# Second expert pair made fixed, and both sets of expert weights issued during the last projection

## The chip, the cores and the metric

One core of a Trainium2 chip runs the whole program. The metric is the device time in microseconds (us) of one execution; lower is better. Inputs are drawn once from a fixed seed, so the routing of tokens to experts is the same in every run.

## What is computed

One encoder layer for 640 token rows (512 prompt rows and 8 x 16 sample rows) of width 1024: a combined projection, forgetting attention and differential attention, an output projection, cross-attention over 256 memory tokens with its own projection back, and a mixture of experts, each as a pre-norm residual. Only the last part and the projection ahead of it are touched. Cut to that:

```
n  = rmsnorm(h) * g_ffn
g  = argmax(n @ w_group + b_group)               # one of 4 groups
e1, e2 = top 2 of the 8 experts of group g       # softmax gate over n @ w_erouter
h  = h + sum over k: gate_k * (silu(n @ w1[e_k]) * (n @ w3[e_k])) @ w2[e_k]
y  = rmsnorm(h) * g_final
```

There are 32 experts with w1, w3 of 1024 x 512 and w2 of 512 x 1024, all float32: 2 MB each, 6 MB an expert, 192 MB in all. 640 rows with two experts each make 1280 assignments. Evaluating the reference's routing on its inputs gives, for experts 0 to 31, these numbers of rows: 31 49 68 39 75 32 47 67 82 41 62 35 28 44 29 49 17 44 61 46 26 50 48 38 20 19 25 18 21 18 31 20. Only experts 2, 4, 7 and 8 have more than 64.

## The kernel before

Work is staged block by block, with a barrier of all engines behind each. The two stages that matter are `residual_block("rm", ...)`, the projection behind memory attention together with the router's logits, and `moe_block`, the experts.

**Projection.** Ten groups of matmuls (five row tiles, two halves of 512 columns), each as three products of split operands (lines 255 to 257). ScalarE writes the high parts of a tile (`xH`) one tile ahead. When a tile of `hN` is evicted, ScalarE and VectorE normalise it into `xs`, TensorE turns it (L1470) and computes its logits (L1459). SyncE issues the DMAs: router weights, two chunks of expert weights (48 and 49), and then for each tile the store of `hN` (L1444) and of `xs` (L1446), each behind its wait, and last it waits for all these stores before the barrier (L1428).

**Chunks and sets.** Weights move as 2 MB chunks into `ring`, six slots. The six chunks of an expert pair (w1 of both, w3 of both, w2 of both) are a set. Sets of even pairs go to `ring`, those of odd pairs to `ring1`, allocated inside `moe_block`. So pair p+2 takes the buffers of pair p.

**Planning.** VectorE with a few small matmuls counts the rows of each expert, sorts the experts by count, and makes 16 pairs. A pair takes ceil(max count / 64) blocks of 128 rows, 64 for each of its two experts. `FIXED = 2`: experts 0 and 1 are always the first pair, whose weights can so be loaded ahead of the plan. The sorted rest is laid out by `R_PLACE` (L2366), which gives the places 1, 3, 5, ... from the front to the largest and the others to the smallest: the second largest pair stands at 4 where the largest stands at 2, as pairs count from 0 and place 0 is fixed. With the row counts above this gives 18 blocks, in the pairs' order 1 1 2 1 2 and then eleven times 1.

**The expert loop.** SyncE loads chunks 50 to 53, waits for `planned`, loads the set of pair 1 (`load(None, 1)`), and then pair p+2 in a loop: each two chunks wait until `w1_done`, `w3_done` or `w2_done` has reached the last block of pair p. They wait for the last block, so a pair of two blocks holds its buffers for both. GpSimd gathers the 128 rows of the next block (`xg`), TensorE runs for each block w1 and w3 (L1943, 32 matmuls each), the turn of the next block's rows (L1924), the turn of the hidden rows (L1951) and w2 (L1960). Ahead of the first block TensorE issues 5 x 9 warm-up matmuls (L273) and then waits for the first gather. At the end ScalarE has stored all blocks and the results are gathered, combined and normalised.

Of the kernel before, what the change touches and what calls it, by code (L numbers as in the profile page):

```python
# [14 lines left out]
F32 = mybir.dt.float32  # L15
# [8 lines left out]
P = 128  # L24
D = 1024
KT = D // P
# [4 lines left out]
T = 5  # L31
# [23 lines left out]

FIXED = 2

Q_AHEAD = 3


# [16 lines left out]
def build(nc, a):  # L77
# [37 lines left out]
    with top:  # L115
# [71 lines left out]
        def load_chunks(sp, c0, c1):  # L187

            for c in range(c0, c1):
                assert parts(c)  # L190
                if c >= SLOTS:
                    sp.wait_ge(used, c - SLOTS + 1)
                for dst, src in parts(c):
                    sp.dma_start(dst, src).then_inc(landed[c % SLOTS], 16)

        def wait_chunk(pe, c):
# [1197 lines left out]
        def residual_block(tag, xT, hN, c0, chunk_range, gain, load=None, mem=None, rows=None,  # L1394
                           router=None, hrows=None, ahead=None):

# [8 lines left out]
            with ExitStack() as c:  # L1405
                xH = dual(c, tag + "xH", [P, KT, NTOK])
                split = Split(c, tag) if ahead is None else ahead.split
# [10 lines left out]
                written = [sem(c, f"{tag}wr{i}") for i in range(2)] if rows is not None else None  # L1418
                h_kept = sem(c, tag + "hk") if rows is not None else None
                groups = [(t, half) for t in range(T) for half in range(2)]  # L1420
# [7 lines left out]
                with nc.Block() as block:  # L1428
                    @block.sync
                    def _(sp):  # L1430
                        for t in range(nm):
                            sp.dma_start(mem[0][:, t, :], a["mem_prompt"][0, t * P:(t + 1) * P, :]).then_inc(lm[t], 16)
                        if load is not None:
                            for t in range(T):
                                sp.dma_start(hN[:, t, :], load(t)).then_inc(ld[t], 16)
                        if router is not None:
                            with nc.allow_non_contiguous_dma("narrow router"):
                                sp.dma_start(router[:, :, 0:NG], a["w_group"][0].rearrange("(k p) n -> p k n", p=P)).then_inc(rin, 16)
                                sp.dma_start(router[:, :, NG:], a["w_erouter"][0].rearrange("(k p) n -> p k n", p=P)).then_inc(rin, 16)
                        load_chunks(sp, *chunk_range)  # L1440
                        if rows is not None:
                            for t in range(T):
                                sp.wait_ge(ev, 2 * t + 2)
                                sp.dma_start(hrows[t * P:(t + 1) * P, :], hN[:, t, :]).then_inc(h_kept, 16)  # L1444
                                sp.wait_ge(scaled, nm + t + 1)
                                sp.dma_start(rows[t * P:(t + 1) * P, :], xs[:, (nm + t) % 2, :]).then_inc(  # L1446
                                    written[(nm + t) % 2], 16)
                        if rows is not None:
                            for i in range(2):
                                sp.wait_ge(written[i], 16 * ((T + 1 - i) // 2))  # L1450
                            sp.wait_ge(h_kept, 16 * T)

                    @block.tensor
                    def _(pe):
# [20 lines left out]
                        for g, (t, half) in enumerate(groups):  # L1475
                            if half == 0:

                                split.ready(pe, done + 1 if t == 0 else 1)
                            if g >= NBANKS:
                                pe.wait_ge(ev, g - NBANKS + 1)  # L1480
                            for k in range(KT):
                                if g == 0 and k == KT // 2:
                                    split.ready(pe)
                                if t == 0 and (half or k >= done):
                                    split.ready(pe)
                                ins = products(ps[g % NBANKS][:, :], xH[:, k, t * P:(t + 1) * P], xT[:, k, t * P:(t + 1) * P],
                                               slot(c0 + 2 + half)[:, k, :], slot(c0 + half)[:, k, :], k == 0, k == KT - 1)
                            ins.then_inc(mm, 1)
                            if t == 0 and half < nm:
                                turn(half)  # L1490
                            if half == 1 and t:
                                turn(nm + t - 1)
# [8 lines left out]
                    def _(act):  # L1501
# [4 lines left out]
                        for n in range(nj):  # L1506
                            t = n - nm + 1
                            if 0 < t < T:
                                split.high(act, xH[:, :, t * P:(t + 1) * P], xT[:, :, t * P:(t + 1) * P])
                            if n < nm:  # L1510
# [9 lines left out]
                            if n >= 2:  # L1520

                                act.wait_ge(turned, n - 1)
                                if rows is not None:
                                    act.wait_ge(written[n % 2], 16 * (n // 2))
                            nc.scalar.activation(xs[:, n % 2, :], source(n), ACT.Copy, scale=rs[:, n:n + 1]).then_inc(scaled, 1)
                            if nm and n == nm:
                                act.wait_ge(read, nm)
                                for k in (0, KT // 2):
                                    mem[4].high(act, mem[3][:, k:k + KT // 2, :], mem[1][:, k:k + KT // 2, :])

                    @block.vector
                    def _(dve):
# [23 lines left out]
                        for g, (t, half) in enumerate(groups):  # L1556
                            if half == 0 and t + 1 < T:
                                o = (t + 1) * P
                                split.low(dve, xH[:, :, o:o + P], xT[:, :, o:o + P])
                            dve.wait_ge(mm, g + 1)  # L1560
# [10 lines left out]
                            if nm and g in (6, 8):  # L1571
                                k = 2 * (g - 6)
                                mem[4].low(dve, mem[3][:, k:k + KT // 2, :], mem[1][:, k:k + KT // 2, :])
                        read_out(nj - 1)


# [150 lines left out]

        def moe_block(xs, ys, hrows):

            with ExitStack() as c:
                gate = sb(c, "gate", [P, 2, T])
                slots = sb(c, "slots", [P, 2 * T], U32)
                plan = sb(c, "plan", [1, BOUNDS + PAIRS + 1], I32)
                ring1 = sb(c, "ring1", [P, 6, 4096])
                landed1 = [sem(c, f"landed1_{j}") for j in range(6)]
                xg = sb(c, "xg", [P, D])
# [10 lines left out]
                hT = sb(c, "hT", [P, ET, P])  # L1749
                hh = sg  # L1750


# [54 lines left out]
                def w(j, t):  # L1807
                    if t:
                        return ring1[:, j, :].rearrange("p (k n) -> p k n", n=512 if j < 4 else 1024)
                    return slot(W_MOE + j) if j < 4 else slot2(W_MOE + j)  # L1810
# [5 lines left out]
                with nc.Block() as block:  # L1816
                    @block.sync
                    def _(sp):
                        load_chunks(sp, W_MOE + 2, W_MOE + SLOTS)

                        def load(p, t):

                            end = None if p is None else sp.value_load(plan[0:1, bass.ds(p + NBLK, 1)], min_val=1, max_val=NBLK)
                            at = [ORDER + 2 + x if p is None else p * 2 + (ORDER + 4 + x) for x in range(2)]
                            experts = [sp.value_load(plan[0:1, bass.ds(o, 1) if p is not None else slice(o, o + 1)],
                                                     min_val=0, max_val=NE - 1) for o in at]
                            for j in range(6):
                                if j % 2 == 0 and end is not None:
                                    sp.wait_ge((w1_done, w3_done, w2_done)[j // 2], end)
                                src = a["w1" if j < 2 else "w3" if j < 4 else "w2"][0][bass.ds(experts[j % 2], 1)]  # L1830
                                sp.dma_start(w(j, t), src.rearrange("a (p k) n -> p (a k) n", p=P)).then_inc(
                                    (landed, landed1)[t][j], 16)

                        sp.wait_ge(planned, 1)
                        load(None, 1)
                        with sp.Fori(0, PAIRS // 2 - 1) as m:
# [14 lines left out]
                    def _(pool):  # L1851
# [8 lines left out]
                        def gather(q, column):  # L1860
# [6 lines left out]
                                                    bounds_check=bound, oob_is_err=False).then_inc(gathered, 16)  # L1867

                        pool.wait_ge(idx_ready, 1)
                        gather(0, idx[:, 0:1])  # L1870
# [364 lines left out]
        with ExitStack() as c1:  # L2235
# [62 lines left out]
            with ExitStack() as c2:  # L2298
                router = sb(c2, "router", [P, KT, NG + NE])
                residual_block("rm", nT, hN, W_MO, (48, 50), 3, rows=xs, router=router, hrows=hrows,  # L2300
                               ahead=rm_ahead)
        moe_block(xs, ys, hrows)


# [90 lines left out]
```

## Time and profile before

| | us |
|---|---|
| median of 3 runs | 1321.17 (1320.55 to 1324.46) |
| the profiled execution: its own time | 1314.69 |
| the profiled execution: its span | 1312.9 |
| barrier behind the projection, start of planning | 765.2 |
| first expert block starts | 803.1 |
| last expert block ends | 1277.5 |
| TensorE busy in the span | 1122.4 (85%) |
| moved by DMA | 325.80 MB, mean 248 GB/s |

Times in the profile are counted from the start of the span. The profile's second part cuts the span into 40 slices of 33 us; its DMA row shows the mean busy share of the 16 DMA engines, and from the 25th slice on it is full nearly everywhere, while TensorE's row stays at 7 to 9 tenths to the last slices. Both cannot be the bound at once; which one is has to be read stretch by stretch.

### The profile page before, as it was taken

The numbers are of one execution on the slowest core, as the hardware profiler recorded it, in microseconds if no ns is written. First come the engines' busy times: TensorE is split into PE (matmuls) and PEld (weight loads), VectorE is DVE, ScalarE is ACT, GpSimd is POOL, SyncE is SP. The second block draws the span as 40 slices with busy tenths as digits, with TensorE's granted clock in tenths as the row PEclk, the third lists the DMA queues.
The fourth block names the chain that finished last, engine by engine and source line by source line (L and its number), as shares of the span: only waits on it lengthen the run. The fifth ranks groups of instructions, "written<-read, shape, count | busy, mean of one in ns | idle before, by whom it ended". The sixth has DMA issues, their size and how long they took to land. (4 is left out here: it accounts for less than half of the span.)

```text
span 1312.9 us, 16868 instructions
## 1 busy us (share of the span) xinstructions
PE 1122.4 (85%) x6470; PEld 737.8 (56%) x6471; DVE 448.5 (34%) x1031; ACT 312.9 (24%) x720; POOL 76.0 (6%) x109
## 2 busy tenths in 40 slices
PE   5999989998787989899899939999999987787870
PEld 4977557777466867798668835444444432223220
DVE  5432644534766354603454251101111010000106
ACT  7121644202466343303344200000000000000002
POOL 3110002000000000000000001000000000000003
PEclk9999999999989989899999959999999999889995
DMA  8213322235906025415074169999999999999986
GB/s 280 73 58 142 132 75 76 73 113 202 399 16 230 1 87 209 161 64 192 1 268 187 80 272 396 429 426 429 401 416 428 429 428 429 426 428 427 429 360 254
DMA packets 73276, 325.80 MB, mean 248 GB/s; under 512 B 17233, under 2 KB 18018, under 8 KB 60930
## 3 DMA queue, kind: packets, MB, share of 16 engines
q1 hardware_dynamic: 64082, 299.81, 56.9%
q0 software_dynamic: 5104, 13.15, 2.7%
q10 hardware_dynamic: 4032, 12.06, 2.3%
q8 instruction: 38, 0.62, 0.2%
q14 instruction: 20, 0.16, 0.0%
HBM read 294.52 MB, written 35.15 MB: 251 GB/s over the span
## 5 line engine op out<-in xcount | busy, mean ns | idle before, releaser
L1943 PE MATMUL bank<-ring,xT 128*64 128x512 f32 x1152 | 265.7, 618 | 39.1 <-DMA ring<-in_w 37.5
L1943 PEld LDWEIGHTS bank<-ring,xT 128*64 128x64 f32 x1152 | 97.3, 143 | 204.8 <-issue 184.3
L1960 PE MATMUL bank<-ring,hT 128*64 128x512 f32 x576 | 127.6, 594 | 16.2 <-ACT hT L1995 14.0
L2165 DVE TENSOR_TENSOR sg<-bank,sg 128x512 f32<-128x512 f32 x18 | 12.5, 692 | 281.3 <-PE bank L1943 281.3
L1960 PEld LDWEIGHTS bank<-ring,hT 128*64 128x64 f32 x576 | 47.6, 137 | 83.7 <-issue 83.7
L214 DVE TENSOR_TENSOR ring_r<-ring,ring_r 128x512 fp32r<-128x512 f32 x128 | 80.2, 688 | 20.9 <-ACT ring_r L209 20.6
L255 PE MATMUL bank<-ring_r,nH_r 128*128 128x512 f32 x200 | 80.6, 403 | 0.3 <-PE bank L257 0.3
L257 PE MATMUL bank<-ring_r,nT_r 128*128 128x512 f32 x200 | 79.0, 395 | 0.0
L256 PE MATMUL bank<-ring_r,nH_r 128*128 128x512 f32 x200 | 78.9, 395 | 0.0
L209 ACT CAST ring_r<-ring 128x512 fp32r<-128x512 f32 x128 | 70.1, 619 | 22.0 <-PEq L1638 14.2
L1991 ACT ACTIVATE sg<-bank 128x512 f32<-128x512 f32 x18 | 10.7, 597 | 259.3 <-PE bank L1943 259.3
L257 PE MATMUL bank<-ring_r,mixT_r 128*128 128x512 f32 x160 | 63.3, 396 | 0.0
L273 PE MATMUL bank<-ident 128*128 128x128 f32 x338 | 48.3, 307 | 11.4 <-PEq L1589 5.2
L2170 DVE COPY yb<-bank 128x512 f32<-128x512 f32 x18 | 12.5, 692 | 132.0 <-PE bank L1960 132.0
L273 PEld LDWEIGHTS bank<-ident 128*128 128x128 f32 x338 | 46.2, 221 | 13.5 <-issue 13.4
L1995 ACT COPY hT<-bank 128x512 f32<-128x512 f32 x18 | 10.5, 585 | 177.8 <-PE bank L1951 177.8
L257 PEld LDWEIGHTS bank<-ring_r,nT_r 128*128 128x128 f32 x200 | 37.5, 188 | 9.3
L255 PEld LDWEIGHTS bank<-ring_r,nH_r 128*128 128x128 f32 x200 | 37.6, 188 | 8.8 <-issue 0.5
L256 PEld LDWEIGHTS bank<-ring_r,nH_r 128*128 128x128 f32 x200 | 37.6, 188 | 8.3
L1079 PE MATMUL bank<-ident,ring 128*128 128x128 f32 x256 | 34.7, 288 | 7.6 <-PEq L801 7.6
L255 PE MATMUL bank<-qnH_r,ring_r 128*128 128x320 f32 x128 | 39.8, 311 | 0.3 <-PE bank L257 0.3
L256 PE MATMUL bank<-mixT_r,ring_r 128*128 128x320 f32 x128 | 39.5, 309 | 0.0
(401 smaller groups left out, 1789.5 us busy)
## 6 DMA issues: line engine op xcount, KB each, us to landing
ring<-in_w SPq DMA_DIRECT2D x96, 2048.0 KB, 31.1
ring<-in_w_in SPq DMA_DIRECT2D x6, 2048.0 KB, 11.3
expert_rows<-dpzero SPq DMA_DIRECT2D x1, 10240.0 KB, 39.6
expert_rows<-yb ACTq DMA_DIRECT2D x18, 512.0 KB, 10.3
ring<-in_cache_mem_k SPq DMA_DIRECT2D x8, 1024.0 KB, 6.0
ring<-in_cache_mem_v SPq DMA_DIRECT2D x8, 1024.0 KB, 8.2
ring<-in_cache_fox_k SPq DMA_DIRECT2D x8, 512.0 KB, 6.5
ring<-in_cache_fox_v SPq DMA_DIRECT2D x8, 512.0 KB, 7.8
```

The costliest lines, as they stand in the source:

```text
L209: nc.scalar.copy(r32(dst), src).then_inc(self.high_done, 1)
L214: nc.vector.tensor_tensor(r32(x), x, r32(high), ALU.subtract).then_inc(self.low_done, 1)
L255: nc.tensor.matmul(out, r32(xh), r32(yh), start=first, stop=False)
L256: nc.tensor.matmul(out, r32(xh), r32(yl), start=False, stop=False)
L257: return nc.tensor.matmul(out, r32(xl), r32(yh), start=False, stop=last)
L273: nc.tensor.matmul(bank[:, 0:P], ident[:, :], ident[:, :], start=True, stop=True)
L1079: ins = nc.tensor.transpose(bank(b, g)[:, jj * PAST + k * P:jj * PAST + (k + 1) * P], cached(b, 0)[:, k, (2 * g + jj) * P:(2 * g + jj + 1) ...
L1943: ins = nc.tensor.matmul(ps[2 + i][64 * x:64 * x + 64, :], xT[:, k, 64 * x:64 * x + 64], w(2 * i + x, t)[:, k, :], start=k == 0, stop=k == ...
L1960: ins = nc.tensor.matmul(ps[5 + half][64 * x:64 * x + 64, :], hT[:, k, 64 * x:64 * x + 64], w(4 + x, t)[:, k, half * 512:(half + 1) * 512] ...
L1991: nc.scalar.activation(sg[:, :], ps[2][:, :], ACT.Silu).then_inc(silu_done, 1)
L2165: nc.vector.tensor_tensor(hh[:, :], ps[3][:, :], sg[:, :], ALU.mult).then_inc(hid_done, 1)
L2170: nc.vector.tensor_copy(yb[:, 0:512], ps[5][:, :])
```

## The change

- `FIXED` becomes 4: experts 2 and 3 are always the second pair. The layout by `R_PLACE` starts behind them.
- `ring1` and its semaphores are allocated ahead of the projection at the top of SBUF, with its slots turned by three. To make room, `xH` shrinks from five tiles to two used in turn.
- In the projection, SyncE issues behind chunks 48 and 49 the first three chunks of the second set (`begin`), and then chunks 50 to 53, which wait until the projection's matmuls have read their slots. The stores of `xs` and `hN` move from SyncE to ScalarE, behind each tile's scaling.
- In `moe_block`, SyncE waits for the last stores and loads the other three chunks of the second set; `load(None, 1)` behind `planned` is gone. GpSimd waits for the stores ahead of its first gather.

```diff
-FIXED = 2
+FIXED = 4
+SECOND_EARLY = 3
...
+        ring1_at = (nc.sbuf_usable_end - SLOTS * 16384) // 32 * 32
+        ring1 = nc.alloc_sbuf_tensor_at("ring1", [P, SLOTS, 4096], F32, offset=ring1_at)
...
+        def load_second(sp, j0, j1):
+            for j in range(j0, j1):
+                src = a["w1" if j < 2 else "w3" if j < 4 else "w2"][0, 2 + j % 2]
+                sp.dma_start(place1(j), src.rearrange("(p k) n -> p k n", p=P)).then_inc(landed1[j], 16)
...
-                xH = dual(c, tag + "xH", [P, KT, NTOK])
+                xH = dual(c, tag + "xH", [P, KT, 2 * P])
...
                         load_chunks(sp, *chunk_range)
-                        if rows is not None:
-                            for t in range(T):
-                                sp.wait_ge(ev, 2 * t + 2)
-                                sp.dma_start(hrows[t * P:(t + 1) * P, :], hN[:, t, :]).then_inc(h_kept, 16)
-                                sp.wait_ge(scaled, nm + t + 1)
-                                sp.dma_start(rows[t * P:(t + 1) * P, :], xs[:, (nm + t) % 2, :]).then_inc(
-                                    written[(nm + t) % 2], 16)
-                        if rows is not None:
-                            for i in range(2):
-                                sp.wait_ge(written[i], 16 * ((T + 1 - i) // 2))
-                            sp.wait_ge(h_kept, 16 * T)
+                        if begin is not None:
+                            begin(sp)
+                            load_chunks(sp, chunk_range[1], W_MOE + SLOTS)
...
-                                split.high(act, xH[:, :, t * P:(t + 1) * P], xT[:, :, t * P:(t + 1) * P])
+                                split.high(act, xH[:, :, (t % 2) * P:(t % 2 + 1) * P], xT[:, :, t * P:(t + 1) * P])
...
+                            if rows is not None:
+                                act.wait_ge(scaled, n + 1)
+                                act.dma_start(rows[n * P:(n + 1) * P, :], xs[:, n % 2, :]).then_inc(written[n % 2], 16)
+                                act.dma_start(hrows[n * P:(n + 1) * P, :], hN[:, n, :]).then_inc(h_kept[n // (T - 1)], 16)
...
+                        if rows is not None:
+                            act.wait_ge(h_kept[0], 16 * (T - 1))
+                            act.wait_ge(written[1], 16 * (T // 2))
...
                     def _(sp):
-                        load_chunks(sp, W_MOE + 2, W_MOE + SLOTS)
+                        for i in range(2):
+                            sp.wait_ge(written[i], 16 * ((T + 1 - i) // 2))
+                        sp.wait_ge(h_kept[1], 16)
+                        load_second(sp, SECOND_EARLY, 6)
...
                         sp.wait_ge(planned, 1)
-                        load(None, 1)
                         with sp.Fori(0, PAIRS // 2 - 1) as m:
...
+                        for i in range(2):
+                            pool.wait_ge(written[i], 16 * ((T + 1 - i) // 2))
                         pool.wait_ge(idx_ready, 1)
                         gather(0, idx[:, 0:1])
...
+                def begin(sp):
+                    load_second(sp, 0, SECOND_EARLY)
```

## Rows read from the trace of the kernel before

**Rows 1.** Stretches of the last third: us, busy by engine, TensorE clock, DMA share, GB/s
```profile
core 0: us, PE busy (x) PEld busy (x) DVE busy (x) ACT busy (x) POOL busy (x), PEclk, DMA share, GB/s
...
788.00:811.00 23.00, 20.78 (x134) 15.35 (x134) 1.29 (x2) 0.68 (x1) 2.30 (x3) 0.91 0.96 392
811.00:945.00 134.00, 128.73 (x624) 55.44 (x622) 19.62 (x30) 7.69 (x13) 7.15 (x12) 1.00 1.01 427
945.00:955.00 10.00, 10.00 (x49) 3.98 (x46) 0.00 (x0) 0.60 (x1) 0.00 (x0) 1.00 0.83 318
955.00:1060.00 105.00, 100.56 (x486) 43.46 (x482) 15.09 (x24) 5.31 (x9) 5.97 (x10) 1.00 1.01 427
1060.00:1250.00 190.00, 149.35 (x650) 57.11 (x652) 20.87 (x32) 7.09 (x12) 7.17 (x12) 0.93 1.01 428
```
**Rows 2.** TensorE by time, expert loop: start, us, line, operation, count [idle before <-releaser]
```profile
803.14 13.95 PE L1943 MATMUL bank<-ring,xT 128*64 128x512 f32 x64 [1.56 <-DVE xT L2156]
819.58 7.09 PE L1960 MATMUL bank<-ring,hT 128*64 128x512 f32 x32 [0.87 <-ACT hT L1995]
826.47 13.93 PE L1943 MATMUL bank<-ring,xT 128*64 128x512 f32 x64
...
1060.22 7.09 PE L1943 MATMUL bank<-ring,xT 128*64 128x512 f32 x32 [0.29 <-DMA ring<-in_w]
1071.75 8.78 PE L1943 MATMUL bank<-ring,xT 128*64 128x512 f32 x32 [4.44 <-DMA ring<-in_w]
...
1186.89 7.09 PE L1943 MATMUL bank<-ring,xT 128*64 128x512 f32 x32 [1.63 <-DMA ring<-in_w]
...
1218.79 8.74 PE L1943 MATMUL bank<-ring,xT 128*64 128x512 f32 x32 [2.23 <-DMA ring<-in_w]
```
**Rows 3.** The same view of all engines, the last block
```profile
1249.65 8.68 PE L1943 MATMUL bank<-ring,xT 128*64 128x512 f32 x32 [2.82 <-DMA ring<-in_w]
...
1270.43 7.09 PE L1960 MATMUL bank<-ring,hT 128*64 128x512 f32 x32 [1.07 <-DMA ring<-in_w]
```
**Rows 4.** The same view around 945 us: TensorE's block starts, SyncE's next issue
```profile
943.10 7.46 PE L1943 MATMUL bank<-ring,xT 128*64 128x512 f32 x33
...
950.35 0.87 SPq L1831 DMA_DIRECT2D ring<-in_w  x2
```
**Rows 5.** Whom SyncE's queue waited for, 920 to 951 us: in total, times, longest
```profile
SPq L1831 <- PE bank L1943: 26.8, 1, 26.8
```
**Rows 6.** Gathers in the windows 818:838, 841:860, 887:905, 911:926: packets, MB, share
```profile
q0 software_dynamic: 144, 0.52, 6.5%
q0 software_dynamic: 144, 0.12, 1.9%
q0 software_dynamic: 144, 0.52, 7.2%
q0 software_dynamic: 144, 0.03, 1.0%
```
**Rows 7.** All engines by time between plan and first block
```profile
787.08 12.68 PE L273 MATMUL bank<-ident 128*128 128x128 f32 x90
...
788.35 3.93 SPq L1831 DMA_DIRECT2D ring<-in_w  x6
788.88 1.08 POOL L1865 DMA_INDIRECT xg<-ffn_rows,ix  x1 [0.90 <-POOL ix L1861]
800.41 1.16 PE L1924 MATMUL bank<-ident,xg 128*128 128x128 f32 x8 [0.66 <-DMA xg<-ffn_rows,ix]
```
**Rows 8.** All engines by time around the end of the projection
```profile
750.42 1.87 PE L1459 MATMUL bank<-router,mixT 128*128 128x36 f32 x16
...
754.32 0.32 SPq L1446 DMA_DIRECT2D ffn_rows<-rmxs  x1
...
761.36 3.63 PE L1459 MATMUL bank<-router,mixT 128*128 128x36 f32 x16 [1.38 <-DVE mixT L1544]
765.24 2.71 SPq L194 DMA_DIRECT2D ring<-in_w  x4
```
**Rows 9.** Page, DMA issues: operation, count, KB each, us from issue to landing
```profile
expert_rows<-yb ACTq DMA_DIRECT2D x18, 512.0 KB, 10.3
```
**Rows 10.** SyncE's weight issues over 788 to 1218 us: duration in ns, min/median/max
```profile
L1831 SPq DMA_DIRECT2D ring<-in_w x90: 332/382/5272, 788.3 to 1217.8; - x90
```

More of the change, by code:

```diff
@@ L194, in load_chunks, with place1 @@
                     sp.dma_start(dst, src).then_inc(landed[c % SLOTS], 16)
+        ring1_at = (nc.sbuf_usable_end - SLOTS * 16384) // 32 * 32
+        ring1 = nc.alloc_sbuf_tensor_at("ring1", [P, SLOTS, 4096], F32, offset=ring1_at)
+        landed1 = []
+        def place1(j):
+            return ring1[:, (j + 3) % SLOTS, :].rearrange("p (k n) -> p k n", n=512 if j < 4 else 1024)
+        def load_second(sp, j0, j1):
+            for j in range(j0, j1):
+                src = a["w1" if j < 2 else "w3" if j < 4 else "w2"][0, 2 + j % 2]
+                sp.dma_start(place1(j), src.rearrange("(p k) n -> p k n", p=P)).then_inc(landed1[j], 16)
         def wait_chunk(pe, c):
@@ L1394, in residual_block @@
         def residual_block(tag, xT, hN, c0, chunk_range, gain, load=None, mem=None, rows=None,
-                           router=None, hrows=None, ahead=None):
+                           router=None, hrows=None, ahead=None, begin=None):
             nm = 2 if mem is not None else 0
@@ L1418, in residual_block @@
                 written = [sem(c, f"{tag}wr{i}") for i in range(2)] if rows is not None else None
-                h_kept = sem(c, tag + "hk") if rows is not None else None
+                h_kept = [sem(c, f"{tag}hk{i}") for i in range(2)] if rows is not None else None
                 groups = [(t, half) for t in range(T) for half in range(2)]
@@ L1485, in _ @@
                                     split.ready(pe)
-                                ins = products(ps[g % NBANKS][:, :], xH[:, k, t * P:(t + 1) * P], xT[:, k, t * P:(t + 1) * P],
+                                ins = products(ps[g % NBANKS][:, :], xH[:, k, (t % 2) * P:(t % 2 + 1) * P], xT[:, k, t * P:(t + 1) * P],
                                                slot(c0 + 2 + half)[:, k, :], slot(c0 + half)[:, k, :], k == 0, k == KT - 1)
@@ L1558, in _ @@
                                 o = (t + 1) * P
-                                split.low(dve, xH[:, :, o:o + P], xT[:, :, o:o + P])
+                                split.low(dve, xH[:, :, o % (2 * P):o % (2 * P) + P], xT[:, :, o:o + P])
                             dve.wait_ge(mm, g + 1)
@@ L1574, in _ @@
                         read_out(nj - 1)
+            return written, h_kept
         def memory_block(mT, mH, split, mkT, mvN, nT, nH, q_split):
@@ L1725, in _, with moe_block @@
                             nc.vector.tensor_scalar(qT[:, g, half:], ps[2 * (g % 4) + 1][:, 0:half], MSC, None, ALU.mult).then_inc(evd, 1)
-        def moe_block(xs, ys, hrows):
+        def moe_block(xs, ys, hrows, ring1, landed1, written, h_kept):
             with ExitStack() as c:
@@ L1735, in moe_block @@
                 plan = sb(c, "plan", [1, BOUNDS + PAIRS + 1], I32)
-                ring1 = sb(c, "ring1", [P, 6, 4096])
-                landed1 = [sem(c, f"landed1_{j}") for j in range(6)]
                 xg = sb(c, "xg", [P, D])
@@ L1750, in moe_block @@
                 hh = sg
+                assert nc.sbuf_base <= ring1_at
                 slot_of = nc.alloc_sbuf_tensor_at("slot_of", [P, 2 * T, P], BF16, offset=nc.sbuf_base - 4096)
@@ L1808, in w @@
                     if t:
-                        return ring1[:, j, :].rearrange("p (k n) -> p k n", n=512 if j < 4 else 1024)
+                        return place1(j)
                     return slot(W_MOE + j) if j < 4 else slot2(W_MOE + j)
@@ L1818, in _ @@
                     def _(sp):
-                        load_chunks(sp, W_MOE + 2, W_MOE + SLOTS)
+                        for i in range(2):
+                            sp.wait_ge(written[i], 16 * ((T + 1 - i) // 2))
+                        sp.wait_ge(h_kept[1], 16)
+                        load_second(sp, SECOND_EARLY, 6)
                         def load(p, t):
[L1823 to L1826, printed above, removed]
+                            end = sp.value_load(plan[0:1, bass.ds(p + NBLK, 1)], min_val=1, max_val=NBLK)
+                            experts = [sp.value_load(plan[0:1, bass.ds(p * 2 + (ORDER + 4 + x), 1)], min_val=0, max_val=NE - 1)
+                                       for x in range(2)]
                             for j in range(6):
-                                if j % 2 == 0 and end is not None:
+                                if j % 2 == 0:
                                     sp.wait_ge((w1_done, w3_done, w2_done)[j // 2], end)
@@ L2299, in build @@
                 router = sb(c2, "router", [P, KT, NG + NE])
-                residual_block("rm", nT, hN, W_MO, (48, 50), 3, rows=xs, router=router, hrows=hrows,
-                               ahead=rm_ahead)
-        moe_block(xs, ys, hrows)
+                landed1 += [sem(top, f"landed1_{j}") for j in range(SLOTS)]
+                def begin(sp):
+                    load_second(sp, 0, SECOND_EARLY)
+                written, h_kept = residual_block("rm", nT, hN, W_MO, (48, 50), 3, rows=xs, router=router, hrows=hrows,
+                                                 ahead=rm_ahead, begin=begin)
+        moe_block(xs, ys, hrows, ring1, landed1, written, h_kept)
 _INS = ["x_prompt", "x_sample", "cache_fox_k", "cache_fox_v", "cache_fox_logf", "cache_diff_k", "cache_diff_v",
```

## The prediction

> **What bounds the kernel now.** The first view is the table of stretches [rows 1]. In it the DMA share and TensorE's busy time have to be read side by side. From 788 us on the DMA share is 0.96 to 1.01 at 392 to 428 GB/s, so the whole expert loop looks DMA-bound. TensorE says otherwise: from 811 to 1060 us it is busy for 239 of 249 us, and only between 1060 and 1250 us does it fall to 149 of 190. One stretch of ten microseconds breaks the pattern: from 945 to 955 us the DMA share is 0.83 and TensorE does not stop. There the DMA engines had nothing to do.
>
> The second view is TensorE by time [rows 2 to 4]. The reader is to see its block starts. 803.14 and 826.47 us are 23.33 us apart, and 943.10 us is the seventh start: (943.10 - 803.14) / 6 = 23.33 us. A block without a stall costs 23.33 us. The first wait for weights is at 1060.22 us, in the twelfth block, and from there every block waits. The starts 1060.22 and 1249.65 us are six blocks apart, 31.57 us each. That is what a set of six chunks, a store and a gather cost when the DMA engines are the bound.
>
> The third view is SyncE's queue. It issues at 950.35 us [rows 4], right behind w1 of the block that started at 943.10 us (7.09 us for w1, rows 2), and had waited 26.8 us for that matmul line [rows 5]. So the gap at 945 to 955 us is a full pair of buffers: pair 4 had two blocks, and SyncE could not reload its buffers before the second. Which pair had two blocks shows in the gathered bytes [rows 6]: a row is 4 KB, so 0.52 MB are 128 rows and 0.12 MB are 29, together the 82 + 75 rows of experts 8 and 4. The next such pair has 0.52 MB and 0.03 MB, 128 + 7 = 135, experts 2 and 7 with 68 + 67. The routing counted from the reference is thus the one that ran.
>
> This gives the end as a chain with two parts. TensorE sets the time from its first block to the second block of the last two-block pair; SyncE is released there. From the release the DMA engines set it. In numbers: first block 803.14 us; release 950.19 us (six blocks and w1: 139.96 + 7.09); from the release 110.03 us to 1060.22 us, when w1 of pair 9 has landed; six periods of 31.57 us to 1249.65 us, w1 of pair 15; and 27.87 us from there to the last block's end at 1270.43 + 7.09 = 1277.52 us [rows 3]. The 110.03 us hold three periods and a restart of 110.03 - 94.71 = 15.32 us. A set released into empty DMA engines therefore has its w1 landed 15.3 us later.
>
> **The change part by part.** *Chunks loaded earlier.* The four chunks 50 to 53 move from 765.24 us to about 751 us, when the tile loop's matmuls have ended [rows 8]. The second set leaves the time behind 788.35 us [rows 7]. Six chunks are about one period, 31.6 us of DMA time, taken out of the loop. What they can give is decided by the release of the next sets. Pair 2 needs the buffers of pair 0, whose w1 ends 7.1 us into the first block, near 809.6 us. So the DMA engines, full today from 788 us, will lie idle until then. And any time that is still won is handed back at the next release by a two-block pair, since a release is counted from TensorE's blocks and TensorE does not stall before it. I put the whole preload at nothing, and the cover that hides it is the release at the last two-block pair. Were that cover gone, the preload would be worth 31.57 us less the later start of the rest, 809.6 - 788.4 = 21.2 us, that is 10.4 us.
>
> *The first block.* The first gather was issued at 788.88 us and read at 800.41 us. But the warm-up matmuls lasted to 787.08 + 12.68 = 799.76 us, and TensorE was idle for 0.66 us alone [rows 7]. A gather that lands sooner gives at most these 0.66 us. It will land sooner: the preload's last chunks end near 790 us (seven chunks of 4.9 us, the 2.1 MB at 428 GB/s [rows 1], from 753 us, and the stores). I take -0.66 us, between -0.66 and 0. Here the rule and the rows part: in the Trainium skill, "Perfetto Trace Analysis", section "Optimization Strategy", the advice is to find the gaps of the most contended engine and make what it depends on start sooner. By that rule the DMA engines, fullest here, would hand on all the time that is moved ahead; it is rival A below.
>
> *The second fixed pair.* This part is not a matter of loading at all. Experts 2 and 3 have 68 and 39 rows, and 68 is over 64: pair 1 now takes two blocks. Before, expert 2 shared a two-block pair with expert 7. Now the sorted rest without 2 and 3 begins 8, 4, 7, 10, 18: pair 3 is (8, 4) with two blocks, pair 5 is (7, 10) with 67 rows, two blocks. The order is 1 2 1 2 1 2 and ten times 1: 19 blocks in place of 18, and the last two-block pair is pair 5, not pair 4.
>
> *The sum.* TensorE starts at 802.48 us. Ahead of the second block of pair 5 lie 1+2+1+2+1+1 = 8 blocks: it starts at 802.48 + 8 x 23.33 = 989.12 us, its w1 is done at 996.2 us, and pair 7 is released. Is this the release that counts? Pair 3 is released in block 3 of the loop, 802.48 + 46.66 + 7.09 = 856.2 us, its w1 has landed at 871.5 us and is wanted at 895.8 us. Pair 5 is released at 926.2 us and without the wait could have landed w1 at 871.5 + 63.1 = 934.6 us, with it at 941.5 us, wanted at 965.8 us. Pair 7 could have landed at 941.5 + 63.1 = 1004.6 us, and lands at 996.2 + 15.3 = 1011.5 us. So each of the three releases holds the DMA engines up, by 7 us or more, and none makes TensorE wait. From there eight periods to w1 of pair 15: 1011.5 + 252.6 = 1264.1 us, and 27.9 us to the end: 1292.0 us against 1277.5 us. TensorE alone would have ended at 802.48 + 19 x 23.33 = 1245.8 us, so the DMA engines do set the end. The same as a difference: two more blocks ahead of the last release, +46.66; one set fewer behind it, -31.57; the first block, -0.66; together +14.4 us.
>
> *The rest.* The stores on ScalarE are ten issues of about 0.3 us [rows 8]; ScalarE is not what the tile loop waits for, and the barrier is set by TensorE's last logits, which end at 765.0 us. The last stores, issued by 755 us, now share the engines with four chunks; a 512 KB store under such a load takes 10.3 us [rows 9], two some 15, so they land near 770 us. SyncE waits for them ahead of the last three chunks, and queued behind it are only these chunks, wanted first in pair 1 after 826 us; GpSimd waits for them too, ahead of a gather that cannot start before 788 us. The smaller `xH` adds no wait: tile t+1 is written after the eviction of tile t-1 had been waited for anyway. All this I cost at 0, with a bound of +6.5 us (rival C). The tail behind 1277.5 us stays.
>
> The profiled execution took 1314.69 us with a span of 1312.9 us, so 1.8 us lie around it. With +14.4 its span is 1327.3 and its time 1329.1 us. The median of the runs is 6.5 us above the profiled one; I carry the difference over to it: 1321.17 + 14.4 = 1335.6 us.
>
> The periods from one start to the next in the DMA-bound part are 31.9 us (1186.89 to 1218.79) and 30.9 us (1218.79 to 1249.65) [rows 2, 3]. As one period enters the difference, this moves it between 14.1 and 15.1 us; the first block adds 0.66 at most. The case's own range is +13.5 to +16, and with the 0.3% that medians of this kernel spread, 1331 to 1341 us.
>
> **The rivals.** *A: the DMA engines are the bound from first to last.* Then the preload's 10.4 us come out whole, the extra block is hidden, and the time is 1310.8 us. For it speaks the share near 1.00 over 450 us; against it the gap at 950 us and TensorE busy without a stall until 1060 us.
>
> *B: the second pair takes one block.* If the rows of expert 2 were 64 or fewer, there would be 18 blocks, 1 1 1 2 1 2 and ten times 1; the release would come seven blocks after the first start, at 972.9 us, and the end at 972.9 + 15.3 + 252.6 + 27.9 = 1268.7 us: -8.8 us, 1312.4 us. This decides at 64 rows. Against it stand the 7 rows of [rows 6] with the count of 68.
>
> *C: SyncE holds up the barrier.* It now issues four more 2 MB chunks between 750.4 us and the barrier at 765 us. Four took 2.71 us with empty queues [rows 8], but a single issue has taken 5.27 us [rows 10]. At that price four take 21.1 us, the barrier comes at 771.5 us, and planning and loop start 6.5 us late: 1342.1 us. It decides from 3.7 us an issue; the queues are empty at 751 us, which speaks against it.
>
> **How the numbers follow.** The forecast has 0.83, A 0.05, B 0.05, C 0.04, and 0.03 is left for what I don't see. The range 1330 to 1342 us covers the forecast's own range and half of C, and leaves out A and B. About 0.3%, 4 us, is what a measurement of this kernel can tell from no change. Slower by more than that hold the forecast and C and a part of the rest: 0.88. Faster hold A and B with a little of the rest: 0.09. Within 0.3%: 0.03.
>
> **What the changed profile would show.** Nineteen blocks, so 38 w1 and w3 groups of 32 matmuls and 20 gathers. DMA share far under 1 between about 791 and 811 us, again between about 845 and 856 us, and short gaps near 924 and 992 us. SyncE issuing near 856, 926 and 996 us. The first wait of TensorE for weights near 1106 us, not 1060. First block near 802.5 us. Last block ending near 1292 us. The prediction is wrong if the gathers show 18 blocks, if TensorE waits for weights before pair 10, if the DMA engines keep on loading through 791 to 811 us, or if the barrier moves from 765 us.

## The result and the profile after

| | before | after |
|---|---|---|
| median, 7 runs each | 1320.55 us | 1333.09 us (1328.18 to 1335.79) |
| ratio, 95% interval | 1 | 1.0092 [1.0067, 1.0117] |
| profiled execution: span | 1312.9 us | 1332.0 us |
| first block starts | 803.1 us | 806.1 us |
| last block ends | 1277.5 us | 1296.7 us |
| loop, first start to last end | 474.4 us | 490.6 us |
| blocks in the loop | 18 | 19 |

The changed kernel is slower by 12.5 us, or 0.9%. All ratios leave out slow executions, of which there was one, 1688.46 us at a mean granted clock of 0.649, in the kernel with pairs 3 and 6 below.

The first view to read is again the table of stretches, which answers to [rows 1]. Columns: us, busy time by engine, granted clock, DMA share, GB/s.

```profile
core 0: us, PE busy (x) PEld busy (x) DVE busy (x) ACT busy (x) POOL busy (x), PEclk, DMA share, GB/s
...
765.00:791.00 26.00, 6.54 (x48) 5.63 (x47) 17.95 (x72) 1.74 (x3) 1.36 (x4) 0.50 1.01 431
791.00:811.00 20.00, 17.83 (x132) 14.53 (x134) 2.62 (x12) 0.00 (x0) 2.49 (x4) 0.91 0.34 127
811.00:845.00 34.00, 33.03 (x162) 13.97 (x158) 4.53 (x7) 3.12 (x5) 1.37 (x3) 1.00 0.91 376
845.00:858.00 13.00, 12.22 (x58) 5.04 (x60) 2.01 (x4) 0.53 (x1) 1.01 (x1) 1.00 0.21 79
858.00:900.00 42.00, 40.25 (x197) 17.48 (x194) 5.68 (x9) 2.37 (x4) 2.39 (x4) 1.00 0.94 390
900.00:918.00 18.00, 17.12 (x86) 7.52 (x84) 2.83 (x5) 1.18 (x2) 1.19 (x2) 1.00 1.01 430
918.00:930.00 12.00, 12.00 (x60) 4.82 (x58) 1.29 (x2) 0.24 (x1) 0.00 (x0) 1.00 0.70 284
930.00:985.00 55.00, 53.13 (x260) 23.26 (x256) 7.85 (x13) 2.81 (x6) 2.58 (x5) 1.00 0.99 414
985.00:1000.00 15.00, 14.24 (x68) 5.82 (x70) 1.95 (x4) 0.75 (x2) 1.02 (x1) 1.00 0.74 310
1000.00:1106.00 106.00, 101.62 (x494) 44.29 (x492) 15.05 (x23) 5.66 (x10) 5.97 (x10) 1.00 1.00 422
1106.00:1270.00 164.00, 130.12 (x572) 48.97 (x569) 17.62 (x27) 5.92 (x10) 5.98 (x10) 0.93 1.01 427
```

The early loads do what they say: from 765 to 791 us the DMA engines are full. Then come four stretches with a share of 0.34, 0.21, 0.70 and 0.74. Where the kernel before had one gap, this one has four. The second view, SyncE's issues in the windows 858:862, 929:932 and 999:1002 us, shows what ended the last three gaps (start, duration).

```profile
859.92 0.87 SPq L1848 DMA_DIRECT2D ring<-in_w  x2
```
```profile
929.90 0.87 SPq L1848 DMA_DIRECT2D ring<-in_w  x2
```
```profile
999.89 0.87 SPq L1848 DMA_DIRECT2D ring<-in_w  x2
```

TensorE by time, which answers to [rows 2 to 4], shows the blocks that release them, the first weights that are late, and the last block:

```profile
806.05 13.95 PE L1961 MATMUL bank<-ring,xT 128*64 128x512 f32 x64 [1.56 <-DVE xT L2174]
...
852.67 13.93 PE L1961 MATMUL bank<-ring,xT 128*64 128x512 f32 x64
...
922.66 13.93 PE L1961 MATMUL bank<-ring,xT 128*64 128x512 f32 x64
...
992.64 13.93 PE L1961 MATMUL bank<-ring,xT 128*64 128x512 f32 x64
...
1109.52 7.09 PE L1961 MATMUL bank<-ring,xT 128*64 128x512 f32 x32
1121.21 9.26 PE L1961 MATMUL bank<-ring,xT 128*64 128x512 f32 x32 [4.61 <-DMA ring<-in_w]
...
1267.28 7.09 PE L1961 MATMUL bank<-ring,xT 128*64 128x512 f32 x32 [2.82 <-DMA ring<-in_w]
1278.28 8.78 PE L1961 MATMUL bank<-ring,xT 128*64 128x512 f32 x32 [3.92 <-DMA ring<-in_w]
...
1289.58 7.09 PE L1978 MATMUL bank<-ring,hT 128*64 128x512 f32 x32 [0.88 <-ACT hT L2013]
```

The starts at 852.67, 922.66 and 992.64 us are the second blocks of pairs 1, 3 and 5, and each is followed 7.25 us later by the issue above. The gathered bytes in the windows 804:822 and 821:844 us, which answer to [rows 6], show what made pair 1 a two-block pair: 0.42 MB are 103 rows, 64 of expert 2 and 39 of expert 3, and the 0.02 MB are the other 4 rows of expert 2, for which a whole block runs.

```profile
q0 software_dynamic: 144, 0.42, 8.3%
q0 software_dynamic: 144, 0.02, 0.5%
```

**Where the 19.1 us between the two spans lie.** The loop has +16.2. The stretch from the end of the tile loop (start of L1459, in the changed kernel L1467) to the first block is 52.7 us before and 50.2 after, -2.5. The first of these starts is at 750.4 us before and 755.9 after, +5.4, and that arose ahead of the changed code: SyncE issues the same load of the cross-attention cache at 571.29 us before and at 576.71 us after, 5.4 us apart already. In all nine other traces the tile loop ends between 753.0 and 755.9 us, in one of them (755.2 us) with the old code up to the plan. The profiled execution of before was an early one there. What the change did in these two traces is +16.2 - 2.5 = +13.7 us, and the medians show +12.5.

### The profile page after: what moved, and what is told of

The parts are those of the page before. It is cut to its first block and busy times, and to the rows that moved or that the text cites. A ratio compares the mean times of both kernels' runs of the same rounds, so it can differ in the third digit from the quotient of the medians.

```text
span 1332.0 us, 17104 instructions
## 1 busy us (share of the span) xinstructions
PE 1147.1 (86%) x6578; PEld 751.7 (56%) x6579; DVE 451.6 (34%) x1036; ACT 314.6 (24%) x722; POOL 77.3 (6%) x111
## 5 line engine op out<-in xcount | busy, mean ns | idle before, releaser
L1961 PE MATMUL bank<-ring,xT 128*64 128x512 f32 x1216 | 277.3, 613 | 34.4 <-DMA ring<-in_w 32.8
L1961 PEld LDWEIGHTS bank<-ring,xT 128*64 128x64 f32 x1216 | 102.8, 141 | 205.8 <-issue 186.0
L1978 PE MATMUL bank<-ring,hT 128*64 128x512 f32 x608 | 134.7, 594 | 17.3 <-ACT hT L2013 14.0
L1978 PEld LDWEIGHTS bank<-ring,hT 128*64 128x64 f32 x608 | 50.3, 137 | 88.5 <-issue 88.5
L225 ACT CAST ring_r<-ring 128x512 fp32r<-128x512 f32 x128 | 70.1, 617 | 22.7 <-PEq L1654 14.8
L289 PEld LDWEIGHTS bank<-ident 128*128 128x128 f32 x338 | 46.8, 223 | 13.4 <-issue 13.4
```

The costliest lines, as they stand in the source:

```text
L225: nc.scalar.copy(r32(dst), src).then_inc(self.high_done, 1)
L289: nc.tensor.matmul(bank[:, 0:P], ident[:, :], ident[:, :], start=True, stop=True)
L1961: ins = nc.tensor.matmul(ps[2 + i][64 * x:64 * x + 64, :], xT[:, k, 64 * x:64 * x + 64], w(2 * i + x, t)[:, k, :], start=k == 0, stop=k == ...
L1978: ins = nc.tensor.matmul(ps[5 + half][64 * x:64 * x + 64, :], hT[:, k, 64 * x:64 * x + 64], w(4 + x, t)[:, k, half * 512:(half + 1) * 512] ...
```

## The experiments

All ratios are against the kernel before on the same chip. "Loop" is the time from the first block's start to the last block's end in the profiled execution, and an order like 1 2 1 2 1 2 gives the blocks of pair 0, pair 1 and so on, with only single blocks behind it. Theory: the end is set by the release behind the last early two-block pair and by the DMA engines from there, so that early loads are handed back and the 19th block costs about 15 us. Rivals: the DMA engines bind throughout and early loads are gained; the moved stores and loads cost by themselves; a block costs its 23.3 us wherever it stands.

### The early loads without the second fixed pair

The changed kernel with two lines altered, as a diff against it. The plan of before makes (29, 16) its second pair on these inputs, so the kernel is the old plan with the new loads.

```diff
-FIXED = 4
+FIXED = 2
...
-                src = a["w1" if j < 2 else "w3" if j < 4 else "w2"][0, 2 + j % 2]
+                src = a["w1" if j < 2 else "w3" if j < 4 else "w2"][0, (29, 16)[j % 2]]
```

> All of the change except the planning: FIXED stays 2, and the set loaded early is that of experts 29 and 16, which the plan of before makes its second pair on these inputs. 18 blocks in the old order 1 1 2 1 2 1.... Theory (the early loads are handed back at the release by the last two-block pair): only the earlier first block is left, 2.5 us as the changed kernel showed it, so between 0 and 3 us faster, ratio 0.998, and the loop from first block start to last block end as before, 474.4 us. Rival (the transfers moved ahead are gained because the DMA engines are the bound throughout): the loop alone is 10.4 us shorter, ratio about 0.990.

Measured: 0.999 [0.9974, 1.0007], loop 475.9 us. The stretches show how the second set is given back:

```profile
765.00:788.00 23.00, 4.29 (x46) 3.53 (x46) 18.02 (x79) 1.74 (x3) 1.36 (x4) 0.50 1.01 430
788.00:811.00 23.00, 21.43 (x137) 15.73 (x137) 1.29 (x2) 1.35 (x2) 2.49 (x4) 0.90 0.37 142
811.00:945.00 134.00, 128.76 (x623) 55.35 (x621) 19.62 (x30) 7.02 (x12) 7.16 (x12) 1.00 0.97 406
945.00:960.00 15.00, 14.13 (x72) 6.37 (x70) 1.98 (x3) 1.18 (x2) 1.19 (x2) 1.00 0.73 288
```

From 788 to 811 us the DMA engines moved 392 GB/s before [rows 1] and 142 now. The first wait for weights is 256.9 us behind the first block's start, where it was 257.1:

```profile
802.46 13.95 PE L1961 MATMUL bank<-ring,xT 128*64 128x512 f32 x64 [1.56 <-DVE xT L2174]
...
1059.40 7.09 PE L1961 MATMUL bank<-ring,xT 128*64 128x512 f32 x32 [0.16 <-DMA ring<-in_w]
```

Twelve megabytes loaded earlier did not move it, because pair 6 is still released by the same block of pair 4. The rival with 0.990 is outside the interval.

### The second fixed pair without the early loads

This diff is against the kernel before.

```diff
-FIXED = 2
+FIXED = 4
```

> The kernel before with FIXED = 4 alone: nothing is loaded earlier, and the second set is still loaded behind the plan. 19 blocks in the order 1 2 1 2 1 2 1.... Theory: two more blocks ahead of the last release and one set fewer behind it, 46.66 - 31.57 = +15.1 us, ratio 1.0115, loop 489.5 us. Rival (the slowdown comes from the moved stores and early loads, not from the plan): within 2 us of before.

Measured: 1.0112 [1.0084, 1.0141], loop 490.8 us. The changed kernel's loop is 490.6 us. So the whole slowdown comes with the one constant, and the moved stores and loads cost nothing in the loop.

### The second fixed pair from experts with few rows

Here the fixed experts are a list, and the sort leaves them out by a constant that is added to their keys. Pair 1 is (3, 5) with 39 and 32 rows. The diff is against the changed kernel.

```diff
+FIRST = (0, 1, 3, 5)
 FIXED = 4
+LARGE_AT = (3, 5)
...
-                        iota = route[:, R_BLOCK:R_BLOCK + NE]
+                        iota = route[:, R_KEY:R_KEY + NE]
...
+    places = list(LARGE_AT) + [p for p in range(FIXED // 2, PAIRS) if p not in LARGE_AT][::-1]
     for r in range(turns):
-        at = R_PLACE + FIXED + 2 * min(2 * r + 1, 2 * (turns - 1 - r))
+        at = R_PLACE + 2 * places[r]
...
+    cst[:, R_KEY:R_KEY + NE] = [x + 1e6 * (x in FIRST) for x in range(NE)]
```

> The changed kernel with experts 3 and 5 (39 and 32 rows) as second fixed pair in place of 2 and 3, so that it takes one block; experts 2 and 7 share a two-block pair again. 18 blocks, two-block pairs 3 and 5. Theory: the last release comes after seven blocks and w1, with eight periods behind it: loop 7 x 23.33 + 7.09 + 15.3 + 8 x 31.57 + 27.9 = 466.2 us, 8.2 less than before, and 2.5 us for the earlier first block: 10.7 us faster, ratio 0.992. Rival (the DMA engines are the bound throughout once the extra block is gone): loop 460.6 us, ratio 0.988. Rival (what costs is the preload's contention and not the 19th block): no faster than before.

Measured: 0.9932 [0.9906, 0.9958], loop 467.7 us. The 1.5 us over the 466.2 are the last term, from w1 of pair 15 to the end: 29.4 us in this trace where before had 27.9. Seven of the nine later traces have 29.4; the part on why the prediction was right shows where the 1.5 us lie. The rival by which the early loads themselves cost falls here: they are all in, and the kernel is faster than before.

The same with the second two-block pair at 6 (`LARGE_AT = (3, 6)`):

> As the kernel with pairs 3 and 5, but the second two-block pair stands at 6: still 18 blocks. Theory: now no two-block pair fills the buffers before the DMA engines have caught up, so they never wait after the first release: w1 of pair 2 lands 7.09 + 15.3 us after the first block's start, 13 periods to pair 15, 27.9 us to the end: loop 460.6 us, ratio 0.9877, 16.3 us faster than before. Rival (places of two-block pairs don't matter, only their number): the same as with pairs 3 and 5.

Measured: 0.9911 [0.9883, 0.9939], loop 465.6 us. The ratios of the two kernels overlap, so the times don't tell them apart; the two loops differ by 2.1 us, where 5.6 were expected. Theory and rival stand half-way here, and the size was off: the 0.9877 worked out lies just outside the interval. No gap is left behind the first set. Between 812 and 850 us the DMA share is 0.92, since the first released set comes in pieces behind w1, w3 and w2 of block 0, and from 850 us on it is 1.01 as expected:

```profile
812.00:850.00 38.00, 36.25 (x180) 15.43 (x178) 5.25 (x8) 3.65 (x5) 2.38 (x4) 1.00 0.92 384
850.00:1000.00 150.00, 144.72 (x698) 62.29 (x696) 20.91 (x32) 7.10 (x12) 7.17 (x12) 1.00 1.01 428
```

W1 of pair 15 lands 436.2 us behind the first start, 3.4 us later than 22.4 + 13 periods. What of this the slow first set doesn't explain I put down to the stores and gathers of the two second blocks, which run while the DMA engines are full and which a period of single blocks does not hold; that part is argued, not shown. An estimate from [rows 6] and the 428 GB/s: two second blocks store 2 x 0.52 MB and gather 0.12 + 0.03 MB, 1.2 MB or 2.8 us.

### Nineteen blocks in another order

The changed plan with experts 2 and 3 fixed, and the other two two-block pairs at 4 and 7 (`FIRST = (0, 1, 2, 3)`, `LARGE_AT = (4, 7)`).

> The changed kernel, experts 2 and 3 still the second fixed pair and 19 blocks as before, but the other two two-block pairs stand at 4 and 7 in place of 3 and 5. Theory: only the release by pair 1 comes late; w1 of pair 3 lands 46.66 + 7.09 + 15.3 = 69.1 us behind the first start, then twelve periods and 27.9 us: loop 475.8 us, and up to 5 us more, since the run with pairs 3 and 6 took 465.6 where 460.6 were worked out. Against before a ratio of 1.001 to 1.005; against the changed kernel 10 to 15 us faster. Rival (the 19th block costs its 23.3 us wherever it stands): no faster than the changed kernel, 1.009.

Measured: 1.0036 [1.0023, 1.005], loop 479.0 us, first wait of over 1 us for weights 335.3 us behind the first start (807.37 us), where the changed kernel has it at 315.2:

```profile
1142.66 7.09 PE L1963 MATMUL bank<-ring,xT 128*64 128x512 f32 x32 [1.63 <-DMA ring<-in_w]
```

With the same 19 blocks and the same loads the loop is 11.6 us shorter than the changed kernel's (the medians on this chip, 1324.16 and 1333.12 us, differ by 9.0, a little under the 10 to 15 expected). Moving the other two two-block pairs thus gives back 11.6 of the 16.2 us by which the changed kernel's loop exceeds the one of before. This does not make the 19th block cheap: 18 blocks with their two-block pairs at 3 and 6 have a loop of 465.6 us, 13.4 us less. W1 of pair 15 lands 451.1 us behind the first start, 3.2 us later than the 69.1 us and twelve periods, much as in the kernel with pairs 3 and 6.

The other end of the scale, 18 blocks with a two-block pair among the stalled ones (`FIRST = (0, 1, 3, 5)`, `LARGE_AT = (3, 12)`), with the theory that a second block runs there in time that TensorE would wait:

> Second fixed pair 3 and 5, two-block pairs at 3 and 12: 18 blocks. Theory: at pair 12 TensorE waits for weights in every block, and a second block runs in time that it would wait: pair 13 starts late by some 20 us, gains 8 us with each pair, and ends with the DMA engines. Loop within 2 us of that with pairs 3 and 6, 465.6 us, ratio 0.991. Rival (a second block among the stalled pairs adds what is left of its 23.3 us at the end): loop over 475 us, ratio 0.998 or more.

Measured: 0.9936 [0.9922, 0.9951], loop 464.1 us. TensorE by time from pair 12 on:

```profile
1144.09 7.09 PE L1963 MATMUL bank<-ring,xT 128*64 128x512 f32 x32 [3.33 <-DMA ring<-in_w]
1155.05 8.78 PE L1963 MATMUL bank<-ring,xT 128*64 128x512 f32 x32 [3.87 <-DMA ring<-in_w]
...
1173.23 13.93 PE L1963 MATMUL bank<-ring,xT 128*64 128x512 f32 x64
...
1196.59 13.93 PE L1963 MATMUL bank<-ring,xT 128*64 128x512 f32 x64
...
1219.91 13.93 PE L1963 MATMUL bank<-ring,xT 128*64 128x512 f32 x64
...
1243.24 7.07 PE L1963 MATMUL bank<-ring,xT 128*64 128x512 f32 x32
1251.39 7.09 PE L1963 MATMUL bank<-ring,xT 128*64 128x512 f32 x32 [1.09 <-DMA ring<-in_w]
```

Three blocks in a row run without a wait and catch up with the DMA engines: the second block of pair 12, and pairs 13 and 14 behind it, until pair 15 waits again. W3 of pair 15 starts 446.6 us behind the first start, and 447.2 us in the kernel with pairs 3 and 6, so the second block placed at 12 has not held up the DMA engines. The rival's 475 us and 0.998 are both outside. So, just, is the 0.991 that was expected; the intervals of this kernel and of the one with pairs 3 and 6 overlap, and only the one trace has the shorter loop.

### The cover of the first gather

The kernel with pairs 3 and 6, and fewer warm-up matmuls, as a diff against that kernel:

```diff
-                        for _ in range(5):
+                        for _ in range(3):
                             warm_up(ps[7])
```

> The kernel with pairs 3 and 6, and 3 x 9 warm-up matmuls in place of 5 x 9 ahead of the first gather's wait. Theory: the preload lets the first gather land 4.2 us after its issue, where it took 11.5, and the warm-up matmuls hide that; with 18 of them gone, at about 0.23 us each at the full clock, the first block starts 4 us earlier and everything behind it too, since all releases are counted from it: ratio to before 0.988. Rival (the clock falls to its lower level and the first blocks run slowly): no faster than with 5 x 9, first block's w1 and w3 over 14 us.

Measured: 0.9897 [0.9878, 0.9916]; 51.8 us become 47.8 between the first logits and the first block, the loop is 465.5 us, as with 5 x 9. The ratios overlap with those of that kernel (0.9911), so it is the trace that shows the 4.0 us. The stretches 790 to 802 us of this kernel:

```profile
790.00:794.00 4.00, 4.00 (x26) 4.00 (x24) 0.44 (x3) 0.00 (x0) 1.27 (x2) 0.50 0.73 302
794.00:798.00 4.00, 4.00 (x32) 4.00 (x31) 0.00 (x0) 0.00 (x0) 0.00 (x0) 0.82 0.28 79
798.00:802.00 4.00, 2.44 (x21) 1.97 (x22) 1.29 (x2) 0.00 (x0) 1.10 (x2) 1.00 0.00 0
```

The clock rises from 0.50 to 1.00, from 1.2 to 2.4 GHz, before the first block in spite of the 18 matmuls fewer. So the faster gather was the early loads' one gift, the warm-up matmuls hid it, and cutting them brings out the 4.0 us. In the kernel before, the same cut could not give this, since TensorE waited 0.66 us for the gather behind all 5 x 9 of them [rows 7]; that was read from the rows, not run. This kernel has the lowest median and ratio of the study, 1305.26 us and 0.990, and beats both kernels. Its 18 blocks and their places are fitted to these inputs.

### The changed kernel once more

> The changed kernel again, beside the others on this chip. Loop 490.6 us in its first trace; ratio 1.009 as before. The distance from the first logits' start behind the tile loop to the first block was 52.7 us in the kernel before and 50.2 us in the changed one's first trace; if the 2.5 us belong to the preload they come back, if to the granted clock of that run, the distance lies between 50 and 52.

Measured: 1.011 [1.0094, 1.0126], loop 490.7 us, first logits to first block 50.2 us again.

| kernel | order | ratio | loop, worked out | loop, measured |
|---|---|---|---|---|
| before | 1 1 2 1 2 | 1 | - | 474.4 |
| early loads alone | 1 1 2 1 2 | 0.999 | 474.4 | 475.9 |
| fixed pair alone | 1 2 1 2 1 2 | 1.011 | 489.5 | 490.8 |
| changed | 1 2 1 2 1 2 | 1.009, 1.011 | 489.5 | 490.6, 490.7 |
| changed, other places | 1 2 1 1 2 1 1 2 | 1.004 | 475.8 to 480.8 | 479.0 |
| single second pair | 1 1 1 2 1 2 | 0.993 | 466.2 | 467.7 |
| single second pair | 1 1 1 2 1 1 2 | 0.991 | 460.6 | 465.6 |
| single second pair | 2 at pairs 3 and 12 | 0.994 | 463.6 to 467.6 | 464.1 |

## Why the prediction was right

**The extra block and the last release.** Predicted: one two-block pair more, the last at pair 5, its second block eight blocks behind the first start, +46.66 - 31.57 = +15.1 us. The loop grew by 16.2 us. Its pieces: from the first start to the release 806.05 to 999.73 us, 193.7 us as worked out; from there to w1 of pair 10, which starts at 1109.52 us and whose w3 is the first to wait long, 109.8 us, where three periods and 15.3 make 110.0; from there five periods in 157.8 us, 31.55 each. These fall 0.4 us short of the sum, and the last term is 1.5 us over it, 29.4 us in place of the 27.9 taken over from before.

This last term was mis-sized, and the granted clock shows why. In both kernels w3 of the last block starts 11.0 us behind its w1, held by its weights. In the changed kernel it had waited 3.92 us and then took 8.78 us, with a granted clock of 0.62 from 1278.3 to 1282.0 us, that is partly at 1.2 GHz, and the end moved with it. Before, it took 7.09 us at 1.00, 2.4 GHz throughout:

```profile
1260.64 7.09 PE L1943 MATMUL bank<-ring,xT 128*64 128x512 f32 x32 [2.32 <-DMA ring<-in_w]
```

There the low clock had stood in the last w1, 8.68 us [rows 3] with 0.50 from 1249.7 to 1252.7 us, and the wait for w3's weights hid it. The run with 19 blocks in another order has it that way round again, w1 8.70 us and w3 7.09 us, and its last term is 27.9 us. The sum took the 27.9 over as if the clock fell at the same place in every kernel.

**The early loads at nothing.** The run with them alone gave 0.999. The step that carried this, that a release counted from TensorE's blocks hands back what was won before it, is shown by the first wait's place (256.9 against 257.1 us) and by the four gaps.

**The first block.** Predicted -0.66 us, bounded between -0.66 and 0. This term was sized too small. In the two traces of the changed kernel it is -2.5 us, in the run with the early loads alone -5.0, in the four other traces with early loads and all 5 x 9 warm-up matmuls -0.9 to -1.0 us. The run without early loads has 52.7 us as before. What the first three share is a clock that fell later or rose sooner. In the early-loads run the three groups of logits took 1.87, 1.95 and 1.98 us, where [rows 8] begin with 1.87 and end with 3.63. In the changed kernel's two traces the second group took 3.30 and 3.05 us, against 3.60 before, and the warm-up matmuls 11.40 and 11.64 us, against 12.68 [rows 7]. The part that belongs to the gather is thus near the -0.66 (-0.9 to -1.0 in the traces whose logits ran nearly as before), and the rest goes with the granted clock. Whether the changed kernel has that clock by its own doing is open: both its traces come to 50.2 us, but by different parts.

**The size.** +14.4 us predicted, 13.7 in the traces, 12.5 by the medians, 14.9 in the second comparison (1333.12 against 1318.19). Of the 2.5 us between 1335.6 and 1333.1 us, 0.6 lie in the base (1321.17 us from three runs, 1320.55 from seven). The first block's term is 1.9 us better than predicted and the loop 1.1 us worse, so two mis-sized terms partly cancel, which is luck. The last 1.2 us lie between the traces and the medians, within what single executions differ by.

**The costs put at nothing.** The barrier kept its distance from the end of the tile loop (14.5 us, to 770.39 us, against 14.8, to 765.25), the four SyncE issues at 756.55 us took 2.53 us, and rival C, by which they hold up the barrier, did not happen. Rival A fell with the early-loads run and rival B, the single-block second pair, came true in the run where it was made so: 466.2 us worked out for the loop, 467.7 measured, and faster than before as it said. The rule weighed beside rival A, in the Trainium skill, "Perfetto Trace Analysis", section "Optimization Strategy", asks to let what the gaps of the most contended engine depend on start sooner. These runs agree with it if it is taken by gaps: a release moved from the eighth block to a place where the DMA engines are not yet empty shortened the loop, while bytes moved ahead of a gap did not.

## What to carry to other kernels

Where two engines hand buffers back and forth, draw the chain from release to release. Work moved ahead of a release is lost if the release is counted from the other engine, and a count of what stands ahead of and behind the last binding release gave the loop to 2 us here. Where no late release bound, it came out 3 to 5 us short. Before a choice in a plan is fixed for the sake of an early load, look at what it does to the plan: here the data of one expert (68 rows, four over a block's 64) cost more than the load could give. A block that runs twice per buffer was dear early, when the other side had caught up and the buffers were full, and cost nothing that shows late, when this engine waited anyway. A term taken over from one trace, like the 27.9 us of the last block, holds the granted clock of that trace too.

## What the runs showed that was not expected

- The order of 18 blocks is worth almost 12 us in the traces: loops of 475.9, 467.7, 465.6 and 464.1 us for two-block pairs at 2 and 4, 3 and 5, 3 and 6, 3 and 12, all with the early loads. By the ratios, 0.999, 0.993, 0.991 and 0.994, only the first stands clear of the others.
- The first gather, of 80 rows, landed 4.3 to 4.5 us after its issue in the seven traces where the early loads had all but ended. It took 7.7 us in the run with the early loads alone, where they still ran for part of it, and 11.5 us in the two traces without early loads, with a weight set in flight.
- The granted clock behind the projection is not the same from trace to trace: the same three groups of logits ran at 2.4 GHz nearly throughout in one trace and fell to 1.2 GHz in nine, which goes with a first block up to 4 us earlier. With one trace of most kernels, whether this belongs to the kernel or to the execution is open.
